# Odd mixer of a transformer kernel: attention outputs written over q, projections and output units in halves, two output banks

### What is the reference?

```python
GRID_W, HEAD_DIM, C_HEADS, NA_KH, NA_KW = 64, 64, 16, 8, 16      # rows = 256 // 64 = 4

def odd_mixer(h, w_qkv, rel_bias, w_out, rows):                  # h: 1 x 256 x 1024
    bsz, s_len, _ = h.shape
    q, k, v = jnp.split(h @ w_qkv, 3, axis=-1)
    q, k, v = (t.reshape(bsz, s_len, C_HEADS, HEAD_DIM) for t in (q, k, v))
    return neighbourhood_attention(q, k, v, rel_bias, rows) @ w_out

def neighbourhood_attention(q, k, v, rel_bias, rows):
    ...
    # each query: all 4 rows x 16 columns around its own, plus a bias by distance
    s = jnp.einsum('bchd,bacwhd->bhcaw', q_r, k_win) * scale + bias
    p = jax.nn.softmax(s.reshape(bsz, h, GRID_W, kh * kw), axis=-1)
    return jnp.einsum('bhcaw,bacwhd->bchd', p, v_win)
...
x = x + odd_mixer(rms_norm(x, mix_norm[1]), w_qkv, rel_bias, w_out, rows)
h = rms_norm(x, ffn2_norm[1])
x = x + 0.5 * swiglu(h, ffn2_w_gate[1], ffn2_w_up[1], ffn2_w_down[1])
```

### What does the change do?

The outputs of a pair go to the place of that pair's q (`QK_hi` and `T_r`) in place of `h_hi` and `h_lo`, and the output units read them there; the wait of the first pair for all projections goes. Pairs leave at steps 7, 9, ... 21 (before: 9, 10, 11, 13, ... 21) and take turns in two PSUM banks, 4 and 5 (before: 4 to 7 for the first four pairs). Units can be issued in two halves. Units 7 to 10 are split, so that units 3 to 11 lie beside steps 0 to 11 (before: 0 to 8); output units 0 and 1 are split around later steps.

```diff
-        def tok_unit(pe, n, half, banks, ready=None, done=None, between=None):
+        def tok_unit(pe, n, half, banks, ready=None, done=None, between=None, parts=(0, 1), src=None):
             slot = n % RING
-            pe.wait_ge(w_lo_ready, n + 1)
+            hi, lo = src or (h_hi, h_lo)
+            if 0 in parts:
+                pe.wait_ge(w_lo_ready, n + 1)
...
-            for tb in range(TB):
+            for tb in parts:
...
-            last.then_inc(w_released, 1)
+            if 1 in parts:
+                last.then_inc(w_released, 1)
...
                 if pair is not None:
-                    if self.inputs_free is not None and pair == 0:
-
-                        act.wait_ge(w_released, self.inputs_free)
                     act.wait_ge(self.out_ready, 2 * pair + 2)
                     for rows, src in self.halves(pair):
-                        m = act.activation(h_hi[rows, pair, :], src, ACT.Copy)
+                        m = act.activation(self.out_hi[rows, pair, :], src, ACT.Copy)
                     m.then_inc(self.hi, 1)
...
-                            lambda g: bias_flat[:, g], (2, 3), out_steps=(9, 10, 11, 13, 15, 17, 19, 21),
-                            out_banks=(4, 5, 6, 7, 4, 5, 4, 5), by_pool=True, rows_reversed=True, inputs_free=first_unit["odd_in"] + 12)
+                            lambda g: bias_flat[:, g], (2, 3), by_pool=True,
+                            rows_reversed=True, out=(QK_hi[:, 0:KC, :], T_r))
...
-        att_odd.values_after[4] = lambda pe: odd_in.wait_read(pe, 10)
...
-        ODD = [("unit", n) for n in range(3)]
-        for s in range(9):
-            ODD += [("att", s), ("unit", 3 + s)]
-        ODD += att(9, 15) + [("out", 0)] + att(15, 19) + [("out", 1)] + att(19, 23) + [("out", 2), ("out", 3)]
-
-        ODD_NEEDS = {0: 2, 4: 4, 5: 5, 8: 7, 12: 9}
+        def halves(*names):
+
+            return [("first" if half == "a" else "second", int(n)) for n, half in (x.split("-") for x in names)]
+
+        ODD = [("unit", n) for n in range(3)] + att(0, 1) + halves("3-a", "3-b") + att(1, 2) + halves("4-a", "4-b") \
+            + att(2, 3) + halves("5-a", "5-b") + att(3, 4) + halves("6-a", "6-b") + att(4, 5) + halves("7-a") \
+            + att(5, 6) + halves("7-b") + att(6, 7) + halves("8-a") + att(7, 8) + halves("8-b") + att(8, 9) + halves("9-a") \
+            + att(9, 10) + halves("9-b", "10-a") + att(10, 11) + halves("10-b") + att(11, 12) + halves("11-a", "11-b") \
+            + att(12, 15) + [("out_first", 0)] + att(15, 17) + [("out", 0)] + att(17, 19) + [("out_first", 1)] \
+            + att(19, 21) + [("out", 1)] + att(21, 23) + [("out", 2), ("out", 3)]
+
+        ODD_NEEDS = {0: 2, 4: 4, 5: 5, 8: 7, 12: 9, 13: 10}
```

More of the change, by code:

```diff
@@ L345, in build, with feat_unit @@
         QUARTERS = [(0, 0), (1, 0), (0, 1), (1, 1)]
-        def feat_unit(pe, n, bank, i=0, ready=None, between=None):
+        def feat_unit(pe, n, bank, i=0, ready=None, between=None, parts=(0, 1)):
             slot = n % RING
-            pe.wait_ge(w_lo_ready, 3 * i + (n + 1))
-            for t in range(2):
+            if 0 in parts:
+                pe.wait_ge(w_lo_ready, 3 * i + (n + 1))
+            for t in parts:
                 if between is not None and t == 1:
@@ L399, in tok_unit @@
                     last = three(pe.matmul, PS[:, banks[tb], :],
-                                 h_hi[:, kk, tb * P:(tb + 1) * P], h_lo[:, kk, tb * P:(tb + 1) * P],
+                                 hi[:, kk, tb * P:(tb + 1) * P], lo[:, kk, tb * P:(tb + 1) * P],
                                  a[:, k, :], b[:, k, :], kk == 0, kk == KC - 1)
@@ L833, in build, with __init__ @@
         class OutProj:
-            def __init__(self, name, w, ready, after, at, banks, alpha=None):
+            def __init__(self, name, w, ready, after, at, banks, alpha=None, src=None):
                 self.u0, self.w, self.ready, self.after, self.alpha = first_unit[name], w, ready, after, alpha
+                self.src = src
                 self.done_before, self.banks = 2 * at, banks
@@ L842, in sp, with pe @@
                     load_unit(sp, self.u0 + j, tok_src(self.w, j // 2, (j % 2) * 512), tok_view)
-            def pe(self, pe, j, following=None):
+            def pe(self, pe, j, following=None, parts=(0, 1)):
                 half, c = divmod(j, 2)
@@ L851, in pe @@
                 tok_unit(pe, self.u0 + j, half, self.banks[c], ready=self.ready if c == 0 else None,
-                         done=out_bank_done if half else None, between=None if following is None else turns)
+                         done=out_bank_done if half else None, between=None if following is None else turns,
+                         parts=parts, src=self.src)
                 if following is not None:
@@ L940, in feats, with pe @@
                 return sum(isinstance(chunk, Proj.Feat) for chunk in self.chunks[:chunks])
-            def pe(self, pe, n):
+            def pe(self, pe, n, parts=(0, 1)):
                 _, chunk, j = self.units[n]
                 first_free, second_free = chunk.free if isinstance(chunk.free, tuple) else (chunk.free, 0)
-                if j == 0 and first_free:
+                if j == 0 and first_free and 0 in parts:
                     self.wait_banks(pe, first_free)
@@ L958, in pe @@
                 elif isinstance(chunk, Proj.Feat):
-                    feat_unit(pe, self.u0 + n, chunk.bank, ready=ready,
+                    feat_unit(pe, self.u0 + n, chunk.bank, ready=ready, parts=parts,
                               between=self.norm.pe_wide if self.feat_first and n == 1 else None)
                 else:
-                    tok_unit(pe, self.u0 + n, j, (chunk.bank, chunk.bank + 1), ready=ready,
+                    tok_unit(pe, self.u0 + n, j, (chunk.bank, chunk.bank + 1), ready=ready, parts=parts,
                              between=turn if self.late and n == 0 else second_bank if j == 0 and second_free else None)
@@ L1044, in __init__ @@
             def __init__(self, name, heads, q, k, v, bias, pt_banks, out_steps=range(7, 23, 2), out_banks=(4, 5) * 4, by_pool=False, sink_of=None, causal=False,
-                         rows_reversed=False, inputs_free=None):
+                         rows_reversed=False, out=None):
                 self.n, self.q, self.k, self.v, self.bias = heads, q, k, v, bias
@@ L1048, in __init__ @@
                 self.pairs_at = {s: pair for pair, s in enumerate(out_steps)}
-                self.values_after, self.by_pool = {}, by_pool
-                self.causal, self.rows_reversed, self.inputs_free = causal, rows_reversed, inputs_free
+                self.by_pool = by_pool
+                self.causal, self.rows_reversed = causal, rows_reversed
+                self.out_hi, self.out_lo = out or (h_hi, h_lo)
                 self.scores = sem(name + "_scores")
@@ L1104, in pe_values @@
                     bank = self.out_banks[g // 2]
-                    if g in self.values_after:
-                        self.values_after[g](pe)
                     if g % 2 == 0 and bank in self.out_banks[:g // 2]:
@@ L1238, in dve @@
                     for rows, src in self.halves(pair):
-                        m = dve.tensor_tensor(h_lo[rows, pair, :], src, h_hi[rows, pair, :].bitcast(F32), ALU.subtract)
+                        m = dve.tensor_tensor(self.out_lo[rows, pair, :], src, self.out_hi[rows, pair, :].bitcast(F32),
+                                              ALU.subtract)
                     m.then_inc(self.lo, 1)
@@ L1913, in build @@
         ffn1_1 = Ffn(2, "ffn1_1", io["ffn1_w_gate"][1], io["ffn1_w_up"][1], io["ffn1_w_down"][1], n_ffn1_1, n_mix_1.x_ready)
-        odd_out = OutProj("odd_out", io["odd_w_out"][0], att_odd.ready, n_ffn2_1.x_ready, 1, ((6, 7), (0, 1)))
+        odd_out = OutProj("odd_out", io["odd_w_out"][0], att_odd.ready, n_ffn2_1.x_ready, 1, ((6, 7), (0, 1)),
+                          src=(QK_hi[:, 0:KC, :], T_r))
         ffn2_1 = Ffn(3, "ffn2_1", io["ffn2_w_gate"][1], io["ffn2_w_up"][1], io["ffn2_w_down"][1], n_ffn2_1, final_x)
@@ L2046, in _ @@
             for what, n in ODD:
-                if what == "unit":
+                if what in ("unit", "second"):
                     odd_in.pool(pool, n)
@@ L2282, in _ @@
                     odd_in.pe(pe, n)
+                elif what == "first":
+                    odd_in.pe(pe, n, (0,))
+                elif what == "second":
+                    odd_in.pe(pe, n, (1,))
+                elif what == "out_first":
+                    if n == 0:
+                        pe.wait_ge(att_odd.lo, 4)
+                    odd_out.pe(pe, n, parts=(0,))
                 elif what == "att":
@@ L2287, in _ @@
                 elif what == "out":
-                    if n == 0:
-                        pe.wait_ge(att_odd.lo, 4)
-                    odd_out.pe(pe, n, following=n_ffn2_1 if n == 3 else None)
```

(1 more changed line is left out.)

### What does the profiler show before the change?

One profiled execution on the slowest core, in us unless ns is written; L12 is line 12 of the kernel. 1 busy time (PEld: TensorE's weight loads), 2 busy tenths in 40 slices (PEclk: granted clock), 3 DMA queues, 4 the chain that ended last, 5 costly groups with the idle time before them and its releaser, 6 DMA issues.

```text
span 1450.3 us, 22862 instructions
## 1 busy us (share of the span) xinstructions
PE 1379.7 (95%) x9133; PEld 1265.1 (87%) x9133; DVE 925.5 (64%) x1254; ACT 657.5 (45%) x847; POOL 150.5 (10%) x143
## 2 busy tenths in 40 slices
PE   6999999899999999999999899999789898899996
PEld 6999987689999999999988799999688887799995
DVE  5655566778555575555655566555769548776667
ACT  5434353655434354334554554343355333354552
POOL 1100004018100000000033400000022300000000
PEclk9999999999999999999999899999989879899998
DMA  7755543226655546655454156555334223455550
GB/s 242 229 176 191 185 145 117 84 60 197 204 174 193 182 153 202 195 175 194 150 178 130 46 182 197 186 180 196 116 118 138 96 73 122 140 196 181 176 199 30
DMA packets 164308, 229.42 MB, mean 158 GB/s; under 512 B 3923, under 2 KB 133202, under 8 KB 164128
## 3 DMA queue, kind: packets, MB, share of 16 engines
q1 hardware_dynamic: 162064, 221.33, 47.1%
q0 software_dynamic: 2192, 7.39, 1.8%
HBM read 227.65 MB, written 1.05 MB: 158 GB/s over the span
## 4 chain that ended last, share of the span: by engine, by line
PE 88%; DVE 7%; ACT 2%; issue 1%; POOL 1%; DMA 0%; DVEq 0%; ACTq 0%; POOLq 0%
PE ps L341 28%; PE ps L342 27%; PE ps L343 27%; PE ps L1090 1%; PE ps L1924 1%; DVE w_lo L283 1%; PE ps L1722 1%; PE ps L496 1%; PE ps L381 1%; PE ps L382 1%; PE ps L383 1%; DVE x_tok L1426 0%; ACT w_hi L275 0%; DVE x_tok L1425 0%; POOL p_sb L1180 0%
## 5 line engine op out<-in xcount | busy, mean ns | idle before, releaser
L283 DVE TENSOR_TENSOR w_lo<-raw,w_hi 128x2048 fp32r<-128x2048 f32 x208 | 485.2, 2334 | 175.9 <-ACT w_hi L275 175.8
L341 PE MATMUL ps<-h_hi,w_hi 128*128 128x256 f32 x1936 | 552.3, 285 | 0.5 <-DVE h_lo L619 0.3
L342 PE MATMUL ps<-h_hi,w_lo 128*128 128x256 f32 x1936 | 550.4, 284 | 0.0
L343 PE MATMUL ps<-h_lo,w_hi 128*128 128x256 f32 x1936 | 550.3, 284 | 0.0
L275 ACT ACTIVATE w_hi<-raw 128x2048 fp32r<-128x2048 f32 x208 | 397.2, 1912 | 275.2 <-PE ps L343 275.1
L341 PEld LDWEIGHTS ps<-h_hi,w_hi 128*128 128x128 f32 x1936 | 374.2, 193 | 4.5 <-issue 2.2
L342 PEld LDWEIGHTS ps<-h_hi,w_lo 128*128 128x128 f32 x1936 | 374.3, 193 | 1.8
L343 PEld LDWEIGHTS ps<-h_lo,w_hi 128*128 128x128 f32 x1936 | 374.1, 193 | 0.0
L341 PE MATMUL ps<-w_hi,gu_hi 128*128 128x512 f32 x400 | 156.2, 391 | 0.0
L342 PE MATMUL ps<-w_hi,gu_lo 128*128 128x512 f32 x400 | 156.2, 391 | 0.0
L343 PE MATMUL ps<-w_lo,gu_hi 128*128 128x512 f32 x400 | 155.6, 389 | 0.0
(11 more groups left out here) (285 smaller groups left out, 1509.4 us busy)
## 6 DMA issues: line engine op xcount, KB each, us to landing
raw<-in_ffn_w_up_dram SPq DMA_DIRECT2D x44, 1024.0 KB, 5.4
raw<-in_ffn_w_down_dram SPq DMA_DIRECT2D x44, 1024.0 KB, 4.9
raw<-in_ffn_w_gate_dram SPq DMA_DIRECT2D x43, 1024.0 KB, 5.4
raw<-in_w_up_dram SPq DMA_DIRECT2D x22, 1024.0 KB, 5.1
raw<-in_w_in_dram SPq DMA_DIRECT2D x14, 1024.0 KB, 5.3
raw<-in_odd_w_qkv_dram SPq DMA_DIRECT2D x12, 1024.0 KB, 5.2
raw<-in_w_down_dram SPq DMA_DIRECT2D x11, 1024.0 KB, 4.9
raw<-in_even_w_in_dram SPq DMA_DIRECT2D x6, 1024.0 KB, 5.3
```

Of the source, the lines that this page charges most:

```text
L283: dve.tensor_tensor(w_lo[slot][:, :], raw[slot][:, :], w_hi[slot][:, :].bitcast(F32), ALU.subtract).then_inc(w_lo_ready, 1)
L341: mm(o, ahi, bhi, start=first, stop=False)
L342: mm(o, alo, bhi, start=False, stop=False)
L343: return mm(o, ahi, blo, start=False, stop=last)
```

### How fast was the old version?

| | |
|---|---|
| median of 3 runs | 1454.45 us (1452.54 to 1456.32) |
| the profiled execution | 1452.13 us, span 1450.3 us |
| TensorE busy | 1379.7 us, 95% of the span |
| VectorE, ScalarE, GpSimd busy | 925.5, 657.5, 150.5 us |
| chain that ended last | TensorE 88%, VectorE 7%, ScalarE 2% |
| odd mixer | from about 710 to about 848 us of the span |

### What did the forecast say?

TensorE was taken to bound the odd mixer while projections are left. Some 10 us lost before and 7 to 8 after gave 2.5 us saved: 1452.0 us, range 1446.5 to 1456.5.

### Did it help?

Run time went up by 0.55%.

The changed kernel takes 1459.69 us (median of 7 runs, 1458.3 to 1463.77) against 1454.88 us (7 runs, 1450.32 to 1456.32): 1.0055 times as long, 95% interval 1.0035 to 1.0075. It is slower; neither the forecast of 1452.0 us, 2.5 us saved, nor the range to 1456.5 holds. The ratio is not the quotient of the two medians, which is 1.0033 (4.8 us): executions of one kernel spread by some 6 us, so effects of a few us are read from the traces as well. The profiled execution took 1458.62 us (span 1456.8, before 1450.3). From the first scores of the odd mixer to the first transposes of the next FFN's norm the timeline of TensorE shows 124.4 us (728.91 to 853.29), before 118.3 (729.17 to 847.47): the mixer holds 6.1 of the 6.5 us.

A forecast was written before the change was run, and what follows sets the result against it.

The forecast's parts named there:

- Fill behind step 15: Last steps of the odd mixer: half output units should save the second idle stretch and its slow clock, 3.6 us.
- Stalls beside the projections: Attention steps beside projections: half units leave 5 us per step, close to the loop; 1 to 2 us of new stalls.
- The gap behind the last projection: From last projection matmul to next transposes: 3 us stay idle, with 3 to 5 us of slow clock behind.
- The sum: Whole odd mixer: 10 us lost before, 7 to 8 after, so 2.5 us saved.
- The strongest way to the other side: Beside the projections: half slots fall short of the loop, stalls lower the clock, 1461 us; chance of slower 0.13.

### Why was the prediction wrong?

**The main cause.** The changed order puts the weight splits, 1.9 us on ScalarE and then 2.3 us on VectorE, at the place of each unit's second half. There they stand in front of the work that the softmax loop (scores, exponential, reciprocal, scaling, transposes) needs next, and less TensorE work lies beside them: TensorE waits 11.2 us in the mixer in place of 5.7. With only the split of output unit 2 moved from behind step 16 to behind step 14, the kernel takes 1.0013 times the time before in place of 1.0055, and TensorE's longest wait, 4.2 us, is gone. With only the splits of the projections moved to the first halves it takes 1.0022, and the waits of 1.3, 1.1 and 0.6 us beside the projections are gone. With both moves it takes 0.9951 (0.9932 to 0.9969), and the waits are 3.2 us: the matmul order in halves is no loss by itself. The reverse shows it too: in the kernel before, with whole units and everything else as it was, that one split put two steps later makes it 1.0034 times as long, and a wait of 1.3 us becomes 5.9.

**Fill behind step 15: the wrong sign.** The prediction counted 3.6 us saved because half output units would fill the last steps. This is the step that failed first; the size of the stalls beside the projections, below, is the second. The prediction looked at where TensorE's matmuls go and not at where the same line of the order sends ScalarE and VectorE. The split that had run beside a whole output unit (5.7 us of TensorE) came in front of the reciprocal of head 15, ready at 828.6 and started at 833.35. TensorE idled 4.2 us there in place of 2.1 before, and the slow clock around it cost 1.7 us, as before (0.98 and 0.85 over 820 to 840). In place of 3.6 us saved, these steps cost 2.1 us more.

The Trainium skill says on the page "PSUM — Partial Sum Buffer", section "Engine vs sequencer instructions", that the queues of ScalarE, VectorE and GpSimd are strict first-in, first-out. The trace agrees: the reciprocal waited 4.7 us behind a split that it had no need of.

**Stalls beside the projections: the right place, too small, and for another reason.** 1 to 2 us were allowed because half a unit leaves 5 us per step in place of 8. Measured were 0.43 + 1.33 + 1.13 + 0.65 = 3.5 us of idling and 1.7 us of slow clock. The chain at the wait of 1.3 us is split on ScalarE from 764.12, split on VectorE to 768.26, scaling of the unit's sums (0.69), high part on ScalarE (0.64), low part on GpSimd (1.30), and only then GpSimd's scaling of the probabilities (1.81), which the transposes wait for. The forecast blamed the length of that loop. With the splits at the first halves and the same half units between the steps, only the 0.4 us is left, so the half units are long enough and the place of the split was the cause.

**The gap behind the last projection: right.** 3 us idle and 3 to 5 us of slow clock were forecast to stay; there are 2.8 and 3.4. VectorE still writes the low part of the last v chunk in front of the reciprocal of head 10, and the transposes come 5.0 us after the end of the last projection matmul, before 4.8 (2.3 of them idle).

**The new places for the outputs: right to count nothing for them.** With the order of before and the outputs in the place of q, two banks and earlier steps, the kernel takes 1.0006 times the time before (0.9982 to 1.0029), and TensorE waits 5.9 us against 5.7.

**The sum.** The prediction had 10 us lost before and 7 to 8 after. Its own terms after (3 us idle, 3 to 5 of slow clock, 1 to 2 of new stalls) add up to 7 to 10, so that they promised 0 to 3 us and not 2.5. Measured were 12.5 us before and 18.0 after: waits went from 5.7 to 11.2 us, and the slow clock cost 6.8 us in both. That is 5.5 of the 6.1 us by which the mixer is longer in the profiled executions; where the other 0.6 us lies is not shown. The strongest way to the other side that was named, half units too short for the loop, stalls and a lower clock within the projections and 1461 us, came near the measured 1459.69 us by luck: only 5.2 us of idling and slow clock lay beside the projections, and the half units were not too short.

**What stays open.** With both moves the waits are 2.5 us less than before, 0.17%, and the mixer is 3.2 us shorter, 0.22%. The medians differ by 0.15%, but the ratio says 0.49% with an interval from 0.31% to 0.68%. The traces fit the medians; how much of the ratio is the slow clock, whose cost varies between executions, is not settled.

### What carries over to other kernels?

When one list sets the order of all engines, halving or moving an entry moves the other engines' share of it as well: write down, for each engine, what now stands in front of the next link of the latency loop. Work with slack, such as splitting weights two units ahead, goes to the earliest place where its buffer is free and enough matmul work lies beside it; here two steps earlier took a wait of 4.2 us away. More even matmul fill gains nothing while a 4 us detour in an in-order queue stands in front of the value that TensorE waits for.

### What did the runs show of the hardware?

- TensorE's clock fell after short waits, and not after each of them. In the changed kernel it went to about 0.5 (the lower level, 1.2 GHz) after a wait of 1.3 us at 772, when TensorE had also stood for 0.4 us at 761; in the stretch with the wait of 1.1 us at 785 it stayed at 1.00. With the output split moved, the wait there was 1.4 us, and the clock showed 0.86 over 780 to 790.
- The cost of the slow clock differed between profiled executions of two kernels with nearly the same waits: 6.8 us in the profile of the kernel before (waits 5.7 us), 3.4 us with the order of before and the new places (waits 5.9 us). The runs of the kernel before beside these experiments lie between 1446.02 and 1457.07 us, a spread larger than the effects here. The Trainium skill, page "TensorE: Matmul & The Clock Gate", section "Part 1: The HAM clock gate (the "warmup" mystery)", says that the clock has just two levels. The granted clocks here agree with two levels: in the changed kernel the stretches of 2 us from 814 to 818 show 0.50.
